# Turning the prompt's keys and values by 32x32 blocks on VectorE instead of 128x128 on TensorE

## The edit

The 12 key tiles (kd, kw) and 12 value tiles (vd, vw) are no longer turned by TensorE and copied by ScalarE. VectorE turns each 32x32 block in place of its 128x512 tile; the blocks then stand in the wrong partitions. For keys four DMAs, one for each group of 32 partitions, write runs of 32 numbers (128 bytes) to where they belong in DRAM. For values 16 DMAs, one for each pair of a partition group and a block column, move the blocks within SBUF into v_nat, from where one store as before writes them out. TensorE's product with the values waits for the moves; VectorE waits, before each key turn, until the stores of the keys before it have landed, and before each value turn until the moves of the value tile before it have. The memory's tiles (mk, mv) and the output tiles are turned as before.

```diff
@@ -321,8 +323,12 @@
         s = DONE[n]
         if UNIT_OF[n] not in PAIR_AT:
             put(s + (4, 1)[n] if n < 2 else s, "evac", n, 0.65 if kind in ("gd", "gw") else 1.3 if kind == "gm" else 0.0)
-        if kind in ("mk", "mv", "kd", "kw", "vd", "vw"):
+        if kind in SQUARED:
+            put(s + 1, "flip", n, 0.65)
+        elif kind[0] == "m" and n < FIRST_IN or kind in ("kd", "kw", "vd", "vw"):
             put(s + (6, 3)[n] if n < 2 else s + (2 if n < FIRST_IN else 1), "nat", n)
+        if kind in ("vd", "vw"):
+            put(s + 3, "vstore", n)
         if kind == "y":
             put(Y_NAT_AT(n), "ynat", n, 0.8)
             put(Y_NAT_AT(n) + (2 if c == 0 else 0), "ysq", n)
...
@@ -459,6 +465,17 @@
 for _t, (_kind, _h, _i, _s) in enumerate(STEPS):
     LAST_STEP[_kind, _h] = _t
 NAT_K = [n for n, t in enumerate(TILES) if t[0] in ("mk", "kd", "kw")]
+KEYS = [n for n, t in enumerate(TILES) if t[0] in ("kd", "kw")]
+
+
+def keys_stored(i):
+
+    first = len(NAT_K) - len(KEYS)
+    return 16 * min(i, first) + 16 * (P // SQ_SIDE) * max(i - first, 0)
+
+
+V_MOVES = (P // SQ_SIDE) ** 2
+VALUES = [n for n, t in enumerate(TILES) if t[0] in ("vd", "vw")]
 NAT_V = [n for n, t in enumerate(TILES) if t[0] in ("mv", "vd", "vw")]
 
 
...
@@ -717,6 +736,10 @@
             "mk": mem_k_prompt.rearrange("a b (t p) h d -> p (a b t) (h d)", p=P),
             "mv": mem_v_prompt.rearrange("a b (t p) h d -> p (a b t) (h d)", p=P),
         }
+        out_blocks = {
+            "kd": k_diff_prompt.rearrange("a b (t i) h c (q j) -> q i (a b t) (h c) j", i=SQ_SIDE, j=SQ_SIDE),
+            "kw": k_win_prompt.rearrange("a b (t i) h (q j) -> q i (a b t) h j", i=SQ_SIDE, j=SQ_SIDE),
+        }
         out_rows = [
             [(k_diff_sample.rearrange("a b s h c d -> (a b s) (h c d)"), 8), (k_win_sample.rearrange("a b s h d -> (a b s) (h d)"), 4)],
             [(v_diff_sample.rearrange("a b s h d -> (a b s) (h d)"), 8), (v_win_sample.rearrange("a b s h d -> (a b s) (h d)"), 4)],
...
@@ -959,6 +982,33 @@
                         else:
                             sp.wait_ge(s_tfree, use["tb"] + 1)
                             sp.dma_start(dst, v_nat[:, h % 2, :, c * P:(c + 1) * P]).then_inc(s_vout[h % 2], 16)
+                    if kind == "flip" and TILES[what][0][0] == "k":
+                        tile_kind, h, c = TILES[what]
+                        j = 2 * h + c if tile_kind == "kd" else h
+                        sp.wait_ge(s_kflip, KEYS.index(what) + 1)
+                        for q in range(P // SQ_SIDE):
+                            src = k_nat[q * SQ_SIDE:(q + 1) * SQ_SIDE, 0:SEQ].rearrange("p (t d) -> p t d", d=SQ_SIDE)
+                            sp.dma_start(out_blocks[tile_kind][q, :, :, j, :], src).then_inc(s_kout, 16)
+                    if kind == "flip" and TILES[what][0][0] == "v":
+                        tile_kind, h, c = TILES[what]
+                        sp.wait_ge(s_vflip, VALUES.index(what) + 1)
+                        if tile_kind == "vd" and h >= 2:
+                            sp.wait_ge(s_ofull, USE["C", LAST_STEP["diff", h - 2]]["ob"] + 1)
+                            sp.wait_ge(s_vout[h % 2], 32)
+                        if tile_kind == "vw":
+                            before = ("diff", 2 + h) if h < 2 else ("dil", h - 2)
+                            sp.wait_ge(s_ofull, USE["C", LAST_STEP[before]]["ob"] + 1)
+                            sp.wait_ge(s_vout[h % 2], 64 if h < 2 else 80)
+                        for q in range(P // SQ_SIDE):
+                            for b in range(P // SQ_SIDE):
+                                src = tall[q * SQ_SIDE:(q + 1) * SQ_SIDE, 1, 0:SEQ].rearrange("p (t b d) -> p t b d", t=NBLK, d=SQ_SIDE)[:, :, b, :]
+                                first = c * P + q * SQ_SIDE
+                                sp.dma_start(v_nat[b * SQ_SIDE:(b + 1) * SQ_SIDE, h % 2, :, first:first + SQ_SIDE], src).then_inc(s_vin, 16)
+                    if kind == "vstore":
+                        tile_kind, h, c = TILES[what]
+                        j = 2 * h + c if tile_kind == "vd" else h
+                        sp.wait_ge(s_vin, 16 * V_MOVES * (VALUES.index(what) + 1))
+                        sp.dma_start(out_nat[tile_kind][:, :, j * P:(j + 1) * P], v_nat[:, h % 2, :, c * P:(c + 1) * P]).then_inc(s_vout[h % 2], 16)
                     if kind == "qrows":
                         sp.wait_ge(s_tfree, use["tb"] + 1)
                         first, count, place = Q_ROWS[what]
...
@@ -1192,12 +1242,12 @@
                 pe.wait_ge(s_tfree, USE["B", t]["tb"] + 1)
                 out_ready(use)
                 if kind == "diff":
-                    pe.wait_ge(s_tfree, USE["nat", AT["vd", h, 1]]["tb"] + 1)
+                    pe.wait_ge(s_vin, 16 * V_MOVES * (VALUES.index(AT["vd", h, 1]) + 1))
                     for kb in range(i + 1):
                         last = nc.tensor.matmul(o_ps[:, 0:2 * P], probs_T[:, kb * P:(kb + 1) * P],
                                                 v_nat[:, h % 2, kb, :], start=(kb == 0), stop=(kb == i))
                 elif kind == "dil":
-                    pe.wait_ge(s_tfree, USE["nat", AT["vw", h, 0]]["tb"] + 1)
+                    pe.wait_ge(s_vin, 16 * V_MOVES * (VALUES.index(AT["vw", h, 0]) + 1))
                     for kb in range(i + 1):
                         last = nc.tensor.matmul(o_ps[:, 0:P], v_nat[:, h % 2, kb, 0:P],
                                                 probs_T[:, kb * P:(kb + 1) * P], start=(kb == 0), stop=(kb == i))
...
@@ -1378,15 +1428,17 @@
                         act.wait_ge(s_keep, KEPT["gd", 3, 1] if kind == "kw" else KEPT["gd", h - 1, 1])
                     nc.scalar.activation(two(kT_t[:, key_slot(kind, h, c), :]), zz, ACT.Copy).then_inc(free, 1)
                 elif kind[0] == "v":
-                    prev = NAT_V[NAT_V.index(n) - 1]
-                    act.wait_ge(s_tfull, USE["nat", prev]["tb"] + 1)
-                    if TILES[prev][0] != "mv":
-                        act.wait_ge(s_keep, KEPT[TILES[prev]])
+                    i = VALUES.index(n)
+                    if i:
+                        act.wait_ge(s_vflip, i)
+                        act.wait_ge(s_keep, KEPT[TILES[VALUES[i - 1]]])
+                    else:
+                        act.wait_ge(s_tfull, USE["nat", AT["mv", H - 1, 0]]["tb"] + 1)
                     nc.scalar.activation(two(tall[:, 0, :]), zz, ACT.Copy).then_inc(free, 1)
                 elif kind == "gm":
 
                     if h == 0:
-                        act.wait_ge(s_tfull, USE["nat", NAT_V[-1]]["tb"] + 1)
+                        act.wait_ge(s_vin, 16 * V_MOVES * len(VALUES))
                         act.wait_ge(s_keep, KEPT["vw", 3, 0])
                     if h >= 2:
                         act.wait_ge(s_gated, h - 1)
...
@@ -1790,6 +1842,19 @@
                     out = cat_t[:, cat_slot(kind, h, c), :]
                     nc.vector.scalar_tensor_tensor(out, out, 0.5, slot, ALU.mult, ALU.mult).then_inc(s_gated, 1)
 
+            def flip(n):
+
+                kind, h, c = TILES[n]
+                wait_tile(dve, n)
+                if kind[0] == "k":
+                    dve.wait_ge(s_kout, keys_stored(NAT_K.index(n)))
+                    nc.vector.transpose(k_nat[:, 0:SEQ], kT_t[:, key_slot(kind, h, c), 0:SEQ]).then_inc(s_kflip, 1)
+                if kind[0] == "v":
+                    i = VALUES.index(n)
+                    if i:
+                        dve.wait_ge(s_vin, 16 * V_MOVES * i)
+                    nc.vector.transpose(tall[:, 1, 0:SEQ], tall[:, 0, 0:SEQ]).then_inc(s_vflip, 1)
+
             def step_max(t, use):
                 kind, h, i, _ = STEPS[t]
                 tp = t % 2
```

More of the change, by code:

```diff
@@ L34 @@
 KT = D_MODEL // P
+SQUARED = ('kd', 'kw', 'vd', 'vw')
 SEQ = 512
@@ L40 @@
 N_MEM = 256
+SQ_SIDE = 32
 H = 4
@@ L671, in hybrid_decoder @@
         s_osq, s_orstd = sem("o_squares"), sem("o_rstd")
+        s_kflip = sem("k_blocks_turned")
+        s_vflip, s_vin = sem("v_blocks_turned"), sem("v_blocks_moved")
         s_kout, s_vout = sem("k_stored"), [sem("v_stored0"), sem("v_stored1")]
@@ L1000, in _ @@
             sp.wait_ge(s_yout, 16 * (2 * NBLK + 1))
-            sp.wait_ge(s_kout, 16 * len(NAT_K))
+            sp.wait_ge(s_kout, keys_stored(len(NAT_K)))
             sp.wait_ge(s_mvout, 16 * H)
@@ L1416, in part_copy @@
                 if k == 0:
-                    act.wait_ge(s_kout, 16 * len(NAT_K))
+                    act.wait_ge(s_kout, keys_stored(len(NAT_K)))
                 else:
@@ L2098, in slot @@
                         evac(what)
+                    elif kind == "flip":
+                        flip(what)
                     elif kind == "mem":
```

## The program it belongs to

```python
z = jnp.einsum('bsd,de->bse', h, w_in)          # h: (512 + 8) x 2048, w_in: 2048 x 7168
kd = kd.reshape(B, S, H_DIFF, 2, DK_DIFF)       # 4 heads x 2 x 128: eight tiles of keys
vd = vd.reshape(B, S, H_DIFF, DV_DIFF)          # 4 heads x 256: eight tiles of values
kw = kw.reshape(B, S, H_DIL, HEAD_DIM)          # 4 heads x 128: four tiles of keys
vw = vw.reshape(B, S, H_DIL, HEAD_DIM)          # 4 heads x 128: four tiles of values
...
p = jax.nn.softmax(s, axis=-1)
a = p[:, :, 0] - lam * p[:, :, 1]
return jnp.einsum('bhqk,bkhd->bqhd', a, v)      # the values are needed token-major here
...
kdp.append(kd); vdp.append(vd)                  # stored whole
kwp.append(kw[:, -keep:]); vwp.append(vw[:, -keep:])
```

## Baseline

| | before |
|---|---|
| median of three runs | 1023.28 us |
| span of the profiled execution | 1024.2 us |
| TensorE busy (matmul) | 1001.9 us, 98% |
| VectorE busy | 724.6 us, 71% |
| ScalarE busy | 441.4 us, 43% |
| chain that ended last, share of TensorE | 91% |
| DMA packets, bytes | 254522, 203.33 MB |
| mean rate of all DMAs | 199 GB/s |

### Profiler output for the unedited kernel

The page is one execution under the profiler, slowest core; times in us unless marked ns, Lnnn a source line. Parts: engine busy times, 40 slices in busy tenths (PEclk is TensorE's granted clock), DMA queues, the critical chain, the costliest instruction groups (busy, mean ns, idle before and its releaser), DMA issues.

```text
span 1024.2 us, 24053 instructions
## 1 busy us (share of the span) xinstructions
PE 1001.9 (98%) x8103; PEld 982.1 (96%) x8103; DVE 724.6 (71%) x2687; ACT 441.4 (43%) x1169; POOL 55.6 (5%) x122
## 2 busy tenths in 40 slices
PE   7899999999999999999999999999999999999995
PEld 7899999999999999999999999999999999999995
DVE  5683267677788877778777667577774786588874
ACT  5673222322333333443343544325565365545552
POOL 0100000000000000000000001000000100000002
PEclk9999999999999999999999999999999999999998
DMA  8864289988878877776866686899661524234424
GB/s 271 276 183 120 65 248 268 291 260 249 253 219 265 253 234 230 229 218 206 247 198 182 190 256 191 227 284 279 193 196 55 157 77 150 94 103 145 124 84 167
DMA packets 254522, 203.33 MB, mean 199 GB/s; under 512 B 12481, under 2 KB 207671, under 8 KB 253751
## 3 DMA queue, kind: packets, MB, share of 16 engines
q1 hardware_dynamic: 253934, 200.67, 65.7%
q10 hardware_dynamic: 464, 1.12, 0.3%
HBM read 189.98 MB, written 11.76 MB: 197 GB/s over the span
## 4 chain that ended last, share of the span: by engine, by line
PE 91%; DMA 2%; DVE 2%; ACT 2%; issue 2%; POOL 0%; DVEq 0%; SPq 0%; POOLq 0%; ACTq 0%
PE z L1101 71%; PE z L1127 8%; PE o_ps L1197 2%; PE s_ps L1160 2%; PE t_ps L1147 2%; DMA w_raw<-in_w_mem_kv_dram 2%; PE t_ps L1187 1%; PE s_ps L1165 1%; PE o_ps L1202 1%; DVE w_lo L1685 1%; PE s_ps L1033 1%; PE o_ps L1206 1%; PE o_ps L1246 1%; ACT w_hi L1355 1%; DMA pages<-in_cache_mem_k_dram 1%
## 5 line engine op out<-in xcount | busy, mean ns | idle before, releaser
L1101 PE MATMUL z<-act_hi,w_hi 128*128 128x260 f32 (+1 forms) x2048 | 442.1, 292 | 1.1 <-DVE w_lo L1685 1.1
L1101 PE MATMUL z<-act_hi,w_lo 128*128 128x260 f32 (+1 forms) x2048 | 423.1, 283 | 0.0
L1101 PE MATMUL z<-act_lo,w_hi 128*128 128x260 f32 (+1 forms) x2048 | 422.2, 283 | 0.0
L1101 PEld LDWEIGHTS z<-act_hi,w_hi 128*128 128x128 f32 x2048 | 322.2, 189 | 7.3 <-issue 2.8
L1101 PEld LDWEIGHTS z<-act_lo,w_hi 128*128 128x128 f32 x2048 | 320.7, 189 | 0.0
L1101 PEld LDWEIGHTS z<-act_hi,w_lo 128*128 128x128 f32 x2048 | 320.3, 189 | 0.0
L1685 DVE TENSOR_TENSOR w_lo<-w_raw,w_hi 128x512 fp32r<-128x512 f32 x302 | 207.2, 688 | 134.7 <-ACT w_hi L1355 133.7
L1355 ACT ACTIVATE w_hi<-w_raw 128x512 fp32r<-128x512 f32 x302 | 186.3, 626 | 201.6 <-PE z L1101 173.6
L1874 DVE CUSTOM_DVE_ANT_0 pages<-pages,q_bc 128x128 f32<-128x128 f32 x640 | 144.5, 288 | 23.0 <-DMA pages<-in_cache_k_win_dram 14.1
L1903 DVE SCALAR_TENSOR_TENSOR v_acc<-pages,dec_a,v_acc 128x256 f32<-128x256 f32 x224 | 94.5, 479 | 1.9 <-DMA pages<-in_cache_v_diff_dram 1.8
L1482 ACT ACTIVATE probs<-probs,st_n 128x128 f32<-128x128 f32 (+3 forms) x48 | 26.8, 558 | 80.1 <-DVE st_n L1813 79.6
(11 more groups left out here) (236 smaller groups left out, 1123.3 us busy)
## 6 DMA issues: line engine op xcount, KB each, us to landing
w_raw<-in_w_in_dram SPq DMA_DIRECT2D x224, 256.0 KB, 4.5
pages<-in_cache_k_diff_dram SPq DMA_DIRECT2D x128, 256.0 KB, 4.9
pages<-in_cache_v_diff_dram SPq DMA_DIRECT2D x128, 256.0 KB, 3.8
w_raw<-in_w_out_dram SPq DMA_DIRECT2D x64, 256.0 KB, 2.9
w_raw<-in_w_mem_kv_dram SPq DMA_DIRECT2D x32, 256.0 KB, 6.1
cat<-in_x_prompt_dram SPq DMA_DIRECT2D x8, 1024.0 KB, 7.9
q_bc<-q_rows_dram SPq DMA_DIRECT2D x32, 256.0 KB, 6.6
pages<-in_cache_mem_k_dram SPq DMA_DIRECT2D x16, 256.0 KB, 6.5
```

What stands on the lines that cost most here:

```text
L1101: last = nc.tensor.matmul(zb[:, bank, 0:b - a], lhs[:, w], rhs[:, kt, a:b], start=(kt == 0 and m == 0), stop=(kt == KT - 1 and m == 2))
```

## Expected

TensorE was taken to bound the kernel where the change acts. Removing 24 tiles' turns at 0.44 us, 10.6 us, gave 1012.7 us; with 3 us allowed for waits the forecast was 1016 us, range 1011 to 1040.

## Measured

New time over old: 1.0901, so slower.

Five runs of the changed kernel have a median of 1115.25 us (1112.87 to 1117.46), against 1022.29 us for five of the kernel before (1022.09 to 1024.01). The ratio is 1.0901, with a 95% interval of 1.0887 to 1.0915: some 93 us slower.

What follows compares the result with a forecast made beforehand.

Steps and rivals of the forecast that it cites:

- The saving: TensorE's path, 12 key and 12 value tiles: removing four 128x128 turns of 0.44 us from each saves 10.6 us.
- VectorE's turn of 128x512: VectorE: 24 turns at 0.69 us, the time of a subtraction that size, 17 us in all, fitting its idle time.
- The step that failed: SyncE: 16 moves hold it 6.9 us a value tile without weight loads; one burst absorbed, two in a row nearly.
- the packets: DMA engines: at 27 ns each, a value tile costs 3.5 us, a key tile 2.6 us more, 73 us in all.
- 3 us of waits: Allowance added to the time for waits for weights or moved blocks, the DMA engines being close to full in the heads.
- The size of an issue: SyncE: each DMA issue was put at 0.43 us, so a value tile holds it 6.9 us.
- The lead of a weight load: Weights are asked for some 11.5 us before VectorE splits them and land in 4.5 us.
- The way to the other side: DMA engines in the heads: 128-byte packets cost 50 ns, weight loads queue behind moves, about 1045 us; slower overall had 0.29.
- a small cost in packets: Key tiles: three more stores and about 2048 packets of 128 bytes, not 512, cost all engines 2.6 us more each.

## Afterwards

### Why the prediction was wrong

Forecast were 1016 us, 1011 to 1040, more likely faster; measured were 1115.25 us. The main cause is the number of DMAs that SyncE has to issue, 16 moves for each value tile. SyncE was nearly full before, so it now asked late for weights and cached pages, and TensorE's idle time grew by 70.0 us. With the values' part alone the kernel took 1090.6 us, and 1025.9 us when four DMAs carried the same packets.

The saving was right in kind, but put too high. It was 24 tiles' turns at 0.44 us, 10.6 us, all of it in the kernel's time. With the values turned on VectorE and only copied by ScalarE, no moves at all, TensorE's busy time fell by 5.4 us, but the kernel took 1020.8 us against 1022.9 us: 2.1 us less (0.4 to 3.9) where half of the 10.6 us was forecast. VectorE's turn of 128x512, put at 0.69 us, took 0.70 us, and was harmless. (Its busy time was read as 41 us of 50 at most; from 300 to 350 us it is 42.35. Nothing hangs on it.)

The step that failed is the one on SyncE, for which, with the packets, 3 us of waits were allowed: "a value tile holds SyncE for 6.9 us ... so one burst should be absorbed and two in a row nearly". Three things in it were wrong.

- The size of an issue. It was taken from a weight load, 0.43 us. A move of 32 partitions took 0.60 us (median), and up to 0.71 us from one to the next, so 16 of them held SyncE for 10.3 to 11.3 us. The lead of a weight load, taken as 11.5 us less 4.5 us of landing, 7 us, was less than one such burst.
- The state of SyncE. The prediction looked at bursts of issues against the lead of the weights, and never asked what else the engine had to do, nor what the cached pages, which it also asks for, would do when late. VectorE waited 62.0 us for pages of keys and 36.7 us for pages of values (4.9 and 1.8 us before), and TensorE 35.4 us for attention results that stood behind them in VectorE's list, against 20.5 us for weights. From 180 to 430 us SyncE had 45 us of waits in 250: besides the issues it reads page numbers, 256 in the whole kernel, each some 0.75 us between two issues, in which no row of the DMA issues shows anything. An engine that is that full cannot catch up between bursts. So the same moves spread over three slots took 1084.9 us against 1090.6 us in bursts, and with the page numbers as constants and every DMA of the change in place the kernel fell from 1115 to 1071 us, while the kernel before did not change with them (1022.7 us).
- Where the risk was looked for. The way to the other side was a DMA share past 1 from small packets, with a price of 50 ns each. The share fell from 0.88 to 0.63 from 200 to 250 us, and from 0.84 to 0.72 from 180 to 430 us. The packets were forecast to keep all 16 engines busy for 73 us more, at 27 ns each; the main queue's share of 65.7% of 1024.2 us and then 63.7% of 1111.1 us is 35 us more. With the same 2048 packets of 128 bytes for each value tile issued in four DMAs and not 16, the kernel with the values' part alone took 1025.9 us in place of 1090.6 us. That is the main cause shown directly: the number of issues on a queue that also loads the weights and the pages. Sixteen issues for a value tile's store in the kernel before, with its packets and TensorE's turns unchanged, cost 26 us by themselves.

On the moves' packets the Trainium skill agrees with what was measured: "DMA: Bandwidth & Descriptors", section "Why small descriptors are slow (HBM only)", states that transfers within SBUF don't suffer the penalty of small descriptors; the kernel with 2048 such packets a value tile took 1025.9 us, and the one with none 1020.8 us. On the issues the measurement differs from what the same page of the Trainium skill calls usual: its section "Issuing engines are not separate DMA queues" says that several issuers only save the sequencer's time to initiate a DMA, "which is usually small relative to the DMA itself". Here the issue of a move took 0.60 us of SyncE, and the move landed 1.9 us after its issue (medians).

The keys were put at a small cost in packets, 2.6 us of all engines for a tile and no hold to speak of. With the keys' part alone the kernel took 1031.8 us, and 1021.5 us with the same four stores in runs of 512 bytes. Runs of 128 bytes also held SyncE: the issue of a weight load behind the four stores took 0.50 to 2.46 us, against 0.43 to 0.46 us behind runs of 512 bytes. With the page numbers as constants the keys' part took 1026.9 us. So about half of its 9 us came over SyncE's full list. The cause of the rest stays open. The weight loads landed no later than without the keys' change (medians of 4.4 and 4.5 us, with constants 5.1 us in both), so a delay of theirs on the DMA engines doesn't show. With the stores issued by ScalarE the kernel took 1029.5 us, but then ScalarE is held.

What a late load costs is more than the wait. TensorE's idle time grew by 70.0 us, and its busy time by 16.9 us in spite of 10.6 us of turns less. In the stretches with waits the mean granted clock fell below 1.00, to 0.83 from 250 to 300 us, that is, part of the time at the lower of its two levels, 1.2 and not 2.4 GHz; it was 1.00 in all of them before. Some 27 us of the loss (16.9 + 10.6) are matmuls made longer after TensorE had been waiting: the projection's 6144 matmuls on the input weights, which the change doesn't touch, have 1312.9 us in the profile's rows and had 1287.4.

The loss is not a sum of its parts. With both causes taken out of the whole change (four DMAs for a value tile, the keys' stores in runs of 512 bytes, and so blocks in wrong places) it took 1034.9 us, where each half, so relieved, took 1025.9 and 1021.5 us. That leads absorb a hold until the list is full, and that from there on each microsecond counts, fits all of these times; it is an explanation, not a measurement. None of the versions that compute the outputs beats the kernel before; the best of them for the whole change, values by way of the output in DRAM with five issues a tile, took 1048.9 us. The kernels with wrong block places show what was to be had: 1020.8 us for the values, 1021.5 us for the keys, 1 to 2 us less than before each.

### What to carry to other kernels

Before giving a queue more DMAs, add up its whole list over a stretch as one would for a compute engine: issues, reads of registers, checks, and the waits that are its only free time. Compare the hold of a burst with the lead of whatever else is in that queue, and the sum with the free time; where the list was full here, spreading gave 6 of 68 us, and fewer and larger issues gave 65. A saving of 10 us on the busiest engine is worth nothing if it hangs on 192 issues in front of that engine's loads. And follow every kind of load in the queue: here TensorE, which doesn't read the cached pages, waited longer for what stood behind them (35.4 us) than for the weights (20.5 us).

### What the runs showed of the hardware

- The length of an issue depends on its form and on what went before: 0.43 us for a weight load of 128 partitions, 0.42 us (median) for a store of 32 partitions in 32 packets of 512 bytes, 0.60 us for a move of 32 partitions in 128 packets of 128 bytes, 0.64 us for 128 partitions in 512 such packets, and 0.50 to 2.46 us for a weight load behind four stores of 512 short runs each.
- GpSimd issued a move in 0.55 us, but never more than seven in a row, with 1.5 to 5.3 us in between.
- One read of four page numbers took 0.30 us, and of one 0.27 us.
- The DMA engines' share fell from 0.84 to 0.72 (180 to 430 us) while weights and pages came later: the engines lacked issues, and a weight load's landing took no longer than before (median 4.3 us against 4.5).
